# Interleaving three accumulation groups over one weight block in a gated decoder layer

**Trace summary.** The page is one execution under the profiler, slowest core; times in us unless marked ns, Lnnn a source line. Parts: engine busy times, 40 slices in busy tenths (PEclk is TensorE's granted clock), DMA queues, the critical chain, the costliest instruction groups (busy, mean ns, idle before and its releaser), DMA issues.

```text
span 1957.8 us, 30329 instructions; the slowest of 8 cores (1951.7 to 1957.8 us)
## 1 busy us (share of the span) xinstructions
PE 1846.2 (94%) x12348; PEld 1152.9 (59%) x12348; DVE 517.5 (26%) x1061; ACT 299.3 (15%) x559; POOL 126.5 (6%) x188
## 2 busy tenths in 40 slices
PE   3378999999999999999999999999999999999996
PEld 1245665466666666666566666666666666666663
DVE  0436631142122221245401012221012310010345
ACT  4231101411111111114510110000100001101121
POOL 1010010000010001000000000000000000000000
PEclk9588999999999999999999999999999999999998
DMA  9998796496777777984186766444343544344605
GB/s 250 167 148 142 107 133 99 67 161 91 108 110 118 117 113 118 164 200 67 27 123 97 117 96 100 66 82 68 66 73 54 88 76 76 67 69 82 109 9 175
DMA packets 54407, 205.65 MB, mean 105 GB/s; under 512 B 3648, under 2 KB 6080, under 8 KB 53760
## 3 DMA queue, kind: packets, MB, share of 16 engines
q0 software_dynamic: 45824, 174.07, 57.4%
q1 hardware_dynamic: 8016, 28.73, 4.7%
q10 hardware_dynamic: 432, 0.91, 0.1%
HBM read 367.92 MB, written 9.84 MB: 193 GB/s over the span
## 4 chain that ended last, share of the span: by engine, by line
PE 90%; DMA 8%; DVE 1%; issue 1%; ACT 0%; POOL 0%; DVEq 0%; SPq 0%; ACTq 0%; POOLq 0%
PE PS L288 82%; DMA ring<-w_ada 6%; PE PS L456 3%; DMA R<-xT 1%; PE PS L387 1%; PE PS L308 1%; DMA ring<-w_in 1%; PE PS L320 1%; DVE R L1246 0%; DVE R L944 0%; PE PS L528 0%; PE PS L348 0%; PE PS L472 0%; DVE SCR L1172 0%; POOL ring L1277 0%
## 5 line engine op out<-in xcount | busy, mean ns | idle before, releaser
L288 PE MATMUL PS<-R,ring 128*128 128x363 bf16 (+2 forms) x9760 | 1520.2, 318 | 7.4 <-ACT R L806 4.2
L288 PEld LDWEIGHTS PS<-R,ring 128*128 128x128 bf16 x9760 | 951.9, 98 | 559.2 <-issue 16.0
L1197 DVE TENSOR_TENSOR R<-PS,MISC 128x363 bf16<-128x363 f32 (+1 forms) x132 | 70.7, 535 | 572.8 <-PE PS L288 572.8
L819 ACT ACTIVATE MISC<-PS 128x363 f32<-128x363 f32 (+1 forms) x132 | 62.1, 472 | 663.8 <-PE PS L288 663.8
L1120 DVE TENSOR_TENSOR R<-PS,R 128x363 f32<-128x363 f32 (+1 forms) x96 | 51.3, 534 | 288.2 <-PE PS L288 286.6
L288 PE MATMUL PS<-R 128*128 128x363 bf16 (+1 forms) x768 | 121.2, 318 | 0.0
L1144 DVE SCALAR_TENSOR_TENSOR R<-PS,modT,R 128x363 f32<-128x363 f32 x128 | 76.2, 595 | 152.7 <-PE PS L288 151.7
L288 PEld LDWEIGHTS PS<-R 128*128 128x128 bf16 x768 | 75.1, 98 | 43.4
L761 ACT ACTIVATE R<-PS 128x363 f32<-128x363 f32 (+1 forms) x96 | 45.4, 473 | 308.2 <-PE PS L288 308.2
L308 PE MATMUL PS<-ring,csilT 128*32 128x256 bf16 x768 | 33.4, 300 | 48.5 <-DMA ring<-w_ada 48.5
L1277 POOL DMA_DIRECT2D ring<-w_fi x44 | 31.4, 714 | 607.3 <-PE PS L288 502.0
(11 more groups left out here) (119 smaller groups left out, 670.4 us busy)
## 6 DMA issues: line engine op xcount, KB each, us to landing
ring<-w_ada POOLq DMA_DIRECT2D x48, 1024.0 KB, 11.3
ring<-w_fi POOLq DMA_DIRECT2D x44, 1024.0 KB, 9.1
ring<-w_in POOLq DMA_DIRECT2D x34, 1024.0 KB, 12.3
R<-xT SPq DMA_DIRECT2D x4, 2180.0 KB, 24.6
R<-xT SPq DMA_DIRECT2D x8, 1088.0 KB, 39.7
ring<-w_pab POOLq DMA_DIRECT2D x16, 512.0 KB, 12.2
ring<-w_fo POOLq DMA_DIRECT2D x8, 1024.0 KB, 9.2
ring<-w_fm POOLq DMA_DIRECT2D x8, 768.0 KB, 7.3
```

The costliest lines, as they stand in the source:

```text
L288: ins = pe.matmul(PS[:, b, 0:n], lhsT=pan[:, k, i * 128:(i + 1) * 128], rhs=rhs[:, k, o0:o0 + n], start=k == 0, stop=k == nk - 1)
L819: act.activation(out=K.sg[:, j % 2, o0:o0 + n], in_=PS[:, K.bank_of[("gate", j, t)], 0:n], func=AF.Silu).then_inc(*K.evA.done(("gate", j, t)))
L1197: dve.tensor_tensor(out=K.actb[:, slot, o0:o0 + n], in0=PS[:, K.bank_of[("up", j, t)], 0:n], in1=K.sg[:, j % 2, o0:o0 + n], op=ALU.mult).t ...
```

**Old kernel.**

| what | value |
| --- | --- |
| median of 3 runs | 1955.2 us (1953.35 to 1956.89) |
| the profiled execution: its own time | 1959.34 us |
| its span, slowest core | 1957.8 us (the cores 1951.7 to 1957.8) |
| PE (matmul) busy | 1846.2 us, 94% |
| PEld (weight load) busy | 1152.9 us, 59% |
| VectorE (DVE) busy | 517.5 us, 26% |
| ScalarE (ACT) busy | 299.3 us, 15% |
| chain that ended last | PE 90%, DMA 8% |
| of it PE at L288 | 82% |

**Computes.**

```python
mod = (jax.nn.silu(c) @ w_ada + b_ada).reshape(n, N_MOD, 1, D_MODEL)
h = _rms(x, g_mix) * (1 + sc_m) + sh_m
b_gate, c_gate, hc, u, v, ga, gb = jnp.split(h @ w_in, idx, axis=-1)
z = c_gate * hc
zfull = jnp.concatenate([conv_prefix, z], axis=1)
ya = b_gate * sum(w_conv[k] * zfull[:, k:k + s] for k in range(CONV_WIDTH))
u = jax.nn.gelu(u)
v = _rms(jax.nn.gelu(v), g_v)
sp = einsum('gts,bnsgc->bntgc', w_causal, vg) + b_sg     # vg: v in chunks of 128 tokens
yb = u * sp
merged = jax.nn.sigmoid(ga) * (ya @ w_pa) + jax.nn.sigmoid(gb) * (yb @ w_pb)
x = x + gt_m * (merged @ w_out)
h2 = _rms(x, g_ffn) * (1 + sc_f) + sh_f
gate, up = jnp.split(h2 @ w_ffn_in, 2, axis=-1)
x = x + gt_f * ((jax.nn.silu(gate) * up) @ w_ffn_out)    # a final rms follows
```

**Modification.** A group takes its three banks first, with their waits, and then goes through the contraction as its outer loop: each weight block is used by three matmuls in a row, one for each block of tokens, into three banks. The last weight block ends all three units. The first two down projections, which called units, now call groups, and wait for the last block of tokens of the last activation before their first matmul. The output projection and the third down projection still call units.

```diff
     def group(name, sig, pan, i, rhs, nk, cols, ts=(0, 1, 2)):
-        for t in ts:
-            unit(name + (t,), sig, pan, i, rhs, nk, cols[t][0], cols[t][1])
+        banks = [next_bank(name + (t,), sig) for t in ts]
+        for k in range(nk):
+            for t, b in zip(ts, banks):
+                o0, n = cols[t]
+                ins = pe.matmul(PS[:, b, 0:n], lhsT=pan[:, k, i * 128:(i + 1) * 128], rhs=rhs[:, k, o0:o0 + n], start=k == 0,
+                                stop=k == nk - 1)
+                if k == nk - 1:
+                    ins.then_inc(*K.full.done(name + (t,)))
...
                 for i in range(2):
                     m = 2 * mp + i
-                    for t in range(3):
-                        if m == 0:
-                            pe.wait_ge(*K.evD.after(("up", j1 - 1, t)))
-                        unit(("fo", b, m, t), K.evD, pan, i, K.actb, j1 - j0, TT[t][0], TT[t][1])
+                    if m == 0:
+                        pe.wait_ge(*K.evD.after(("up", j1 - 1, 2)))
+                    group(("fo", b, m), K.evD, pan, i, K.actb, j1 - j0, TT)
                 K.panel_end[n] = ("fo", b, m, 2)
```

**Effect.** New time over old: 1.0169, so slower.

The changed kernel took 1990.64 us in the median of 4 runs (1978.12 to 2328.61), beside 1954.28 us for the kernel before on the same chip. The ratio is 1.0169, with a 95% interval of 1.0140 to 1.0198: slower, by less than 2%. Two of the four runs are longer for a reason that nothing in the change explains, a lower granted clock on one die in the longest, which the ratio leaves out, and on two cores early in the profiled one (2001.55 us); the other two took 1978.12 and 1979.74 us, some 25 us more than before. The traces are read on core 0, which went from 1954.1 us to 1974.3 us.

A forecast was written before the change was run, and what follows sets the result against it. The prediction took TensorE as the bound where the change acts. Exposed evictions of 9 us (u stage), 3.6 us (first two down projections) and 1.1 us (third) summed to 13.7, said as 13 us: forecast 1968 us, range 1957 to 1982.

The forecast's parts named there:

- I take no gain per matmul: Group matmuls at L288: reordering them leaves about 156 ns each, because the repeated weight loads are not dropped; no gain counted.
- Waits for evictions: Banks ready only at a group's end expose evictions in few places, in the u stage and down projections: 13.7 us.
- In the u stage the forecast said 9 us: Short gating matmuls before bank reuse: about 1 us at four places, about 2.5 us at two with two gatings.
- The down projections: 3.6 us forecast: The first two down projections need the last activation block whole: 1.6 us and a handshake, 1.8 us each.
- The third waits 1.1 us, as forecast: The third down projection starts with its second block; 1.1 us was added for it.
- The strongest way to the other side: Repeated weight blocks cost no changeover: some 5 ns for two thirds of 10000 matmuls, 33 us back, near 1935 us; faster 0.12.

**Why the prediction was wrong.**

The forecast was 1968 us, slower by 13 us, with a range up to 1982; the kernel before took 1954.3 us and the changed one 1990.6 us in the median, 1978 to 1980 us in its quickest executions. The direction was right. What was missed is a second cost as large as the whole forecast. That the two quickest executions still lie inside the range is in part luck, because the waits were set 6 us too high.

- **Main cause: a wider spacing of the matmuls, 13 us.** The step that failed is "I take no gain per matmul": it was carried on as no change per matmul, so that a loss stood in the sum at nothing, without a reason. With the contraction outside, each matmul reads its moving operand from where the one before it stopped: the three token blocks of a row lie side by side in SBUF, and where rows have 1088 tokens the next row follows at once. From 1600 to 1800 us, with TensorE busy throughout, 1287 matmuls fit in instead of 1299, so 155.40 ns apiece instead of 153.96, and 1.44 ns x 9024 = 13 us (1.39 ns and 12.5 us from the start times). The runs place the cause in the order in which the token blocks are read. With the weight blocks moved apart and the token blocks still in succession the spacing stayed at 155.3 ns (1288 matmuls) and the kernel was 1.2% slower than before. With the weights repeated but the activations taken from rows five apart it was 154.0 ns. With the blocks of the same row taken backward it was 154.3 ns. Repeated weights alone, and alternating banks alone, left it at 154.0 ns. Why this order costs time is open. Reading on from the last address is not enough by itself: the step from the first block to the second reads on too and takes 153.3 ns, as with rows apart (153.5), while the step from the second to the third takes 157.5 instead of 153.8. Nor need the next row follow at once: in the u stage (the projections between which the short gating matmuls run) it begins two tokens further, and a group of 48 matmuls took 7.64 instead of 7.57 us, about as much more for each matmul. The Trainium skill, "TensorE: Matmul & The Clock Gate", section "Back-to-back issue gap", gives the columns over 2.4 GHz plus about 2.5 ns for a matmul by itself, an estimate of 153.75 ns for 363 columns, and says of a stream of load and matmul pairs that "at large N it over-counts". The 153.96 ns before, in such a stream, agree with the formula and not with that remark, and the 155.40 ns after lie above the formula, which knows no reading order.
- **Waits for evictions: right in kind, smaller in size.** The forecast had 13.7 us, and the new waits are 7.4 us. With the late hand-overs alone, in the old order of matmuls, the kernel took 1969.7 us beside 1957.6, ratio 1.0057 (7.8 to 14.3 us by its interval), with the spacing of before; the new waits and the clock below add up to 9.7 us. In the u stage the forecast said 9 us. Measured were four waits of 0.2 to 0.6 us, where one gating stands between two groups, and two of 1.6 us, where two gatings and the modulation matmuls do: 4.6 us. The four were set at 1 us each, but the short gating matmuls take 0.7 us of the 1.4 us eviction, and the modulation columns cover two of them further.
- **The down projections: 3.6 us forecast, 1.7 measured.** The second waits 1.7 us for the last product, as forecast (1.8). Before the first stand modulation matmuls, whose own wait for ScalarE (0.8 us, there before too) hides it. The third waits 1.1 us, as forecast.
- **Not foreseen: the clock.** A wait in the merge stage grew from 1.2 to 1.8 us, and after it the granted clock of 7 cores stood for 3.4 us at 1.2 GHz, where before it had stayed at 2.4 GHz. With the late hand-overs alone, the 120 matmuls behind that wait took 20.33 us on core 0 instead of 18.66, so about 1.7 us. In the four kernels in which this wait was 1.2 us the clock stayed up there on all 32 cores, and in the seven in which it was 1.8 us it fell on 47 of 56. That the longer wait brought the clock down is read from this, and was not tried by itself; what spared the other nine cores is open.
- **The sum on one core.** 12.5 us of spacing, 7.4 us of new waits, 0.6 us more of the old one and 1.7 us of clock are 22.2 us. Core 0 grew by 20.2 us. Other things on it moved both ways, as they do from core to core: its waits for the first modulation weights went from 46.9 to 41.5 us, those for the first activations from 2.4 to 4.4, and at the start of the FFN the clock was at its lower level for 6.8 instead of 3.4 us (6.8 us on two cores of eight before and on six after). So the sum closes only to a few us.
- **The strongest way to the other side did not exist.** The prediction gave up to 33 us to a weight block that needs no changeover when it repeats, 5 ns for each of two thirds of the matmuls. From the start times only 3 ns lie above the 151 ns of 363 columns, which would be some 20 us, and none of it came: all 9024 loads are still there, and one weight block for a whole unit of 16 matmuls left the spacing at 154.0 ns and the kernel at a ratio of 1.0011 (0.9991 to 1.0030). The Trainium skill, same page, section "Step-by-step: what each phase is for", says that weights can be loaded once for many matmuls; in these traces every matmul has a load (12348 of each). Whether leaving the loads out would gain time, no run here shows.

**What to carry to other kernels.**

In this kernel every matmul has its own weight load, repeated or not, and the loads lie under the matmuls: using a weight block for several matmuls in a row gained nothing, while filling several banks together made them all ready at once and exposed their evictions wherever only short work followed. Count the matmuls in a stretch in which the engine shows as fully busy: a loss of 1% had no wait and no idle time there, and it added up over thousands of matmuls. If blocks of one row must be used in succession, try them from last to first: here this alone brought the spacing from 155.4 to 154.3 ns. A run that moves two things at once can point at the wrong one: with weights and activations both moved apart, the repeated weights seemed to be the cause.

**What the runs showed of the hardware.**

Matmuls of 363 columns that take the three token blocks of a row in ascending order start 155.6 ns apart on average, instead of 154.2 ns in the kernel before, and the steps are uneven: 153.3, 157.5 and 155.8 ns. With the operands five rows apart they are 153.5, 153.8 and 155.2 ns, on average 154.2, and backward through the row 154.5 ns on average. It is so with repeated weights or without, and with one bank or with three in turn. A weight load that repeats the one before it costs and gains nothing: the spacing stays at that of before. Whether another offset, block width or place of the blocks in the row would do the same was not tried.
